# A two-layer hybrid decoder trunk: gate products and sigmoids in the q projection, LRU exponents between attention's, indexer blocks half a group forward

**Profile.** One profiled execution on the slowest core, in us unless ns is written; L12 is line 12 of the kernel. 1 busy time (PEld: TensorE's weight loads), 2 busy tenths in 40 slices (PEclk: granted clock), 3 DMA queues, 4 the chain that ended last, 5 costly groups with the idle time before them and its releaser, 6 DMA issues.

```text
span 1376.8 us, 17026 instructions
## 1 busy us (share of the span) xinstructions
PE 1297.3 (94%) x6225; PEld 1019.5 (74%) x6225; DVE 803.4 (58%) x1322; ACT 551.5 (40%) x849; POOL 98.7 (7%) x107
## 2 busy tenths in 40 slices
PE   3999996889999999999999999878999999999996
PEld 2777773676888888888867767547868888888886
DVE  3647899556753734537465589975565334344353
ACT  3733536623631413324246345554264133242331
POOL 3100001002000000000120000100200000000012
PEclk8999998998999999999989999979989999999998
DMA  9763343211334253342245434410214332333221
GB/s 314 243 204 123 123 155 120 92 47 46 107 100 150 90 164 92 106 153 93 77 139 168 138 123 156 164 48 0 93 32 137 96 103 91 93 105 91 93 76 61
DMA packets 73397, 158.56 MB, mean 115 GB/s; under 512 B 6528, under 2 KB 10872, under 8 KB 73336
## 3 DMA queue, kind: packets, MB, share of 16 engines
q1 hardware_dynamic: 59904, 108.61, 25.2%
q0 software_dynamic: 12800, 48.76, 10.6%
q10 hardware_dynamic: 632, 0.39, 0.1%
HBM read 155.64 MB, written 2.10 MB: 115 GB/s over the span
## 4 chain that ended last, share of the span: by engine, by line
PE 83%; DVE 12%; DMA 2%; issue 2%; ACT 1%; POOL 0%; POOLq 0%; DVEq 0%; SPq 0%; ACTq 0%
PE bank L634 23%; PE bank L636 23%; PE bank L635 23%; DVE idx_acc L1593 3%; DVE best L1591 3%; PE bank L679 2%; DMA first_mod<-in_w_mod_dram 2%; DVE w_lo L1407 2%; PE bank L599 2%; PE bank L537 1%; PE bank L852 1%; PE bank L832 1%; PE bank L731 1%; DVE turned_ring L1544 1%; PE bank L889 1%
## 5 line engine op out<-in xcount | busy, mean ns | idle before, releaser
L1407 DVE TENSOR_TENSOR w_lo<-w_raw,w_hi 128x1024 fp32r<-128x1024 f32 (+1 forms) x216 | 237.6, 1114 | 360.4 <-ACT w_hi L968 360.4
L968 ACT ACTIVATE w_hi<-w_raw 128x1024 fp32r<-128x1024 f32 (+1 forms) x216 | 203.7, 960 | 493.5 <-PE bank L636 491.7
L634 PE MATMUL bank<-a_hi,w_hi 128*128 128x512 f32 x896 | 370.1, 413 | 9.1 <-DVE a_lo L1449 6.2
L635 PE MATMUL bank<-a_lo,w_hi 128*128 128x512 f32 x896 | 351.9, 393 | 0.0
L636 PE MATMUL bank<-a_hi,w_lo 128*128 128x512 f32 x896 | 351.6, 392 | 0.0
L634 PEld LDWEIGHTS bank<-a_hi,w_hi 128*128 128x128 f32 x896 | 169.6, 189 | 61.5 <-issue 24.2
L634 PE MATMUL bank<-b_hi,w_hi 128*128 128x512 f32 x512 | 199.7, 390 | 0.0
L636 PE MATMUL bank<-b_hi,w_lo 128*128 128x512 f32 x512 | 199.3, 389 | 0.0
L635 PE MATMUL bank<-b_lo,w_hi 128*128 128x512 f32 x512 | 199.2, 389 | 0.0
L635 PEld LDWEIGHTS bank<-a_lo,w_hi 128*128 128x128 f32 x896 | 169.9, 190 | 39.1 <-issue 3.8
L636 PEld LDWEIGHTS bank<-a_hi,w_lo 128*128 128x128 f32 x896 | 169.6, 189 | 36.6
(11 more groups left out here) (267 smaller groups left out, 1412.7 us busy)
## 6 DMA issues: line engine op xcount, KB each, us to landing
mod_raw<-in_w_mod_dram POOLq DMA_DIRECT2D x40, 1024.0 KB, 6.0
w_raw<-in_w_up_dram SPq DMA_DIRECT2D x64, 512.0 KB, 3.7
w_raw<-in_w_down_dram SPq DMA_DIRECT2D x64, 512.0 KB, 3.7
w_raw<-in_w_in_dram SPq DMA_DIRECT2D x48, 512.0 KB, 3.7
w_raw<-in_w_out_dram SPq DMA_DIRECT2D x16, 512.0 KB, 3.8
first_mod<-in_w_mod_dram SPq DMA_DIRECT2D x4, 1024.0 KB, 19.6
first_mod<-in_w_mod_dram POOLq DMA_DIRECT2D x4, 1024.0 KB, 15.3
x_in<-in_x_dram POOLq DMA_DIRECT2D x4, 512.0 KB, 15.0
```

The costliest lines, as they stand in the source:

```text
L634: mm(o, wh, hi(kk), start=first, stop=False)
L635: mm(o, wh, lo(kk), start=False, stop=False)
L968: last = af(hi, src, ACT.Copy)
L1407: last = tt(lo, src, hi.bitcast(F32), ALU.subtract)
```

**Old kernel.**

- time, median of 3: 1375.38 us (1375.34 to 1380.4)
- profiled execution, own time: 1378.46 us
- its span: 1376.8 us
- TensorE busy: 1297.3 us (94%)
- VectorE busy: 803.4 us (58%)
- ScalarE busy: 551.5 us (40%)
- chain that ended last: PE 83%, DVE 12%, DMA 2%, issue 2%, ACT 1%

**Reference program.**

```
h = x * (1 + sc1) + sh1
q, k, v, qi, ki, wi, xr, yg = split(h @ w_in)              # 4 x 512, 512, 64, 8, 512, 512 columns
idx = sum_h relu(qi_h . ki) * wi_h;  keep the 128 best keys of each query (causal)
attn = softmax(q . k, kept keys only) @ v                    # 4 heads of 128
xc = causal_conv4(xr)
r, i = sigmoid(xc @ w_gate_a + b_a), sigmoid(xc @ w_gate_x + b_x)   # block-diagonal
a = exp(-8 * r * softplus(-lam));  u = sqrt(1 - a*a) * (i * xc)
lru = scan(h = a * h + u) * gelu(yg)
mix = concat(rms_norm(attn), rms_norm(lru)) @ w_out
x = layer_norm(alpha * x + (1 + g1) * mix)
h2 = x * (1 + sc2) + sh2
x = layer_norm(alpha * x + (1 + g2) * (relu(h2 @ w_up)**2 @ w_down))
```

**Modification.**

- The sixteen gate matmul instructions of a layer (eight products of `blk` and `xc`, two instructions each) leave their place behind yg and run inside the q group, a pair at steps 6, 12, 18 and 24; their sigmoids run on ScalarE between the weight splits for yg.
- The exponent and the tanh of the recurrence (`decay`) run one tile at a time behind attention's exponents of units 0 to 3; `lru_input` moves from units 0-3 to 2-5, the square roots from unit 5 to 6, `lru_scan` from units 6-9 to 7-10, the squares by one unit.
- The indexer's score blocks 1, 2, 3 run in xr's second half, v's first half and v's second half, instead of v's two halves and k.
- Top-k reaches other rounds at the same places: 38 instead of 45 before attention, and one or two rounds a unit instead of one in it.
- Buffers are placed elsewhere; the constant `ident_d` (identity times 1024) goes and its two uses multiply by 1024 themselves.

```diff
@@ TensorE
-                group("xr", ..., between={HALF: lambda: late_mod(l, 2)})
...
-                group("v", ..., between={
-                    **{2 * h + 1: idx_head(1, h) for h in range(IDX_HEADS)},
-                    **{HALF + 2 * h + 1: idx_head(2, h) for h in range(IDX_HEADS)}, HALF: lambda: late_mod(l, 4)})
+                group("xr", l, a_high, a_low, nothing, between={
+                    **dict(zip((19, 20, 22, 23, 25, 26, 28, 29), (idx_head(1, h) for h in range(IDX_HEADS)))),
+                    HALF - 1: turn_wi, HALF: lambda: late_mod(l, 2)})
+                group("v", l, a_high, a_low, nothing, between={
+                    **{2 * h + 1: idx_head(2, h) for h in range(IDX_HEADS)},
+                    **{HALF + 2 * h + 1: idx_head(3, h) for h in range(IDX_HEADS)}, HALF: lambda: late_mod(l, 4)})
                 group("k", l, a_high, a_low, nothing, between={
                     **dict(zip((2, 6, 11, 15), map(turn_v, range(HEADS)))),
-                    **{4 + 3 * h: idx_head(3, h) for h in range(IDX_HEADS)}, HALF + 1: lambda: late_mod(l, 6)})
+                    HALF + 1: lambda: late_mod(l, 6)})
-                group("q", l, a_high, a_low, nothing, between={HALF: lambda: late_mod(l, 8)})
+                def gate_pair(m):
+                    def run():
+                        pe.wait_ge(gate_in, l * 64 + 64)
+                        pe.wait_ge(conv_done, l * LT + (m + 1))
+                        for g, (b, name) in enumerate(((4, f"gr{m}"), (5, f"gi{m}"))):
+                            pe.wait_ge(free_s[b], uses_before(b, name, l))
+                            mm(banks[b][:, :], blk[:, g, m, :], xc[:, m, :], start=True, stop=True).then_inc(full_s[b], 1)
+                    return run
+                group("q", l, a_high, a_low, nothing, between={
+                    **{6 + 6 * m: gate_pair(m) for m in range(LT)}, HALF: lambda: late_mod(l, 8)})
...
-                pe.wait_ge(gate_in, l * 64 + 64)
-                for m in range(LT):
...
-                        mm(banks[b][:, :], blk[:, g, m, :], xc[:, m, :], start=True, stop=True).then_inc(full_s[b], 1)
@@ ScalarE
+                split_hi("yg", l, 0)
+                gate_out(0)
+                gate_out(1)
+                split_hi("yg", l, 1)
+                gate_out(2)
+                gate_out(3)
+                split_hi("yg", l, 2)
+                q_out()
+                split_hi("yg", l, PAIRS - 1)
+                slot(l, "out0", yg_out)
...
                     expo(u)
                     if u >= 1:
                         probs_turned(u - 1)
-                    if u == 5:
+                    if u < LT:
+                        decay(u)
+                    if u == 6:
@@ VectorE
-                for p, rounds_ in enumerate((4, 8, 13, 18)):
+                for p, rounds_ in enumerate((5, 10, 15, 20)):
                     topk(rounds_)
-                    idx_add(3, (2 * p, 2 * p + 1))
...
-                topk(22)
-                slot(l, "yg", (k_out, lambda: topk(28), lambda: topk(34)))
-                topk(36)
-                slot(l, "out0", (q_out, lambda: topk(41), lambda: topk(45)))
+                topk(21)
+                slot(l, "yg", (k_out, lambda: topk(26), lambda: topk(29)))
+                topk(30)
+                slot(l, "out0", (q_out, lambda: topk(34), lambda: topk(38)))
...
                 for u in range(len(UNITS)):
                     row_max(u)
-                    topk(min(45 + u + 1, 3 * per))
-                    if u < LT:
-                        lru_input(u)
-                    elif 6 <= u < 6 + LT:
-                        lru_scan(u - 6)
+                    topk(min(38 + 3 * u // 2 + 1, 3 * per))
+                    if 2 <= u < 2 + LT:
+                        lru_input(u - 2)
+                    elif 7 <= u < 7 + LT:
+                        lru_scan(u - 7)
```

More of the change, by code:

```diff
@@ L165, in trunk_kernel @@
         a_lo = sb("a_lo", [P, DK, T], F32R, a_at + 8 * K2)
-        th = sb("lru_root", [P, LT, T], F32, a_at)
-        gi = sb("lru_gate", [P, LT, T], F32, a_at + 4 * K2)
+        probs = sb("probs", [P, 3, T], F32, a_at)
         lru_a = sb("lru_a", [P, LT, T], F32, a_at + 8 * K2)
@@ L180, in trunk_kernel @@
         qi = sb("qi_rot", [P, 4, T], F32, b_at)
+        th = sb("lru_root", [P, LT, T], F32, b_at)
         attn_hi = sb("attn_hi", [P, HEADS, T], F32R, b_at)
@@ L199, in trunk_kernel @@
         xr = sb("xr", [P, LT, T + CONV - 1], F32, xr_at)
[L200 to L203, removed]
+        gi = sb("lru_gate", [P, LT, T], F32, xr_at)
+        mask_0 = sb("mask_0", [P, P], F32R)
+        ident_r = sb("ident_r", [P, P], F32R)
         ln_sq = sb("ln_sq", [P, 2, T], F32, xr_at)
@@ L215, in trunk_kernel @@
         mask = sb("mask", [P, 9 * P], F32R, acc_at)
+        root_diag = sb("root_diag", [P, 2, P], F32, acc_at)
         first_rows = sb("first_rows", [P, 2, T], F32, acc_at)
@@ L241, in trunk_kernel @@
         ident = sb("ident", [P, P])
-        ident_d = sb("ident_d", [P, P])
         ones_d = sb("ones_d", [P, P])
@@ L471, in _ @@
                              pattern=[[-1, P]], channel_multiplier=1).then_inc(p_const, 1)
[L472 to L475, removed]
             gp.memset(ones_d[:, :], 1.0 / D).then_inc(p_const, 1)
@@ L481, in _ @@
             load_stage(FIRST_STAGES - 1)
-            pool.wait_ge(p_const, 11)
+            pool.wait_ge(p_const, 9)
             def layer(l):
@@ L769, in layer @@
                         for at, f in ((8 * s - 8, first_strips), (8 * s - 6, first_cols))})
-                    pe.wait_ge(p_const, 11)
+                    pe.wait_ge(p_const, 9)
                     late_mod(l, 0)
@@ L783, in layer @@
                 last.then_inc(full_s[4], 1)
[L784 to L793, removed]
                 def idx_head(i, h):
@@ L804, in turn_v, with turn_wi @@
                     return run
+                def turn_wi():
+                    pe.wait_ge(free_s[4], uses_before(4, "kiwi", l) + 1)
+                    pe.wait_ge(free_s[4], uses_before(4, "wi", l))
+                    for n in range(TT):
+                        last = turn(banks[4][:, n * IDX_HEADS:(n + 1) * IDX_HEADS],
+                                    ring[64:64 + IDX_HEADS, ring_of("kiwi"), n * P:(n + 1) * P],
+                                    ident[64:64 + IDX_HEADS, 64:64 + IDX_HEADS])
+                    last.then_inc(full_s[4], 1)
+                group("xr", l, a_high, a_low, nothing, between={
+                    **dict(zip((19, 20, 22, 23, 25, 26, 28, 29), (idx_head(1, h) for h in range(IDX_HEADS)))),
+                    HALF - 1: turn_wi, HALF: lambda: late_mod(l, 2)})
+                late_mod(l, 3)
                 group("v", l, a_high, a_low, nothing, between={
-                    **{2 * h + 1: idx_head(1, h) for h in range(IDX_HEADS)},
-                    **{HALF + 2 * h + 1: idx_head(2, h) for h in range(IDX_HEADS)}, HALF: lambda: late_mod(l, 4)})
+                    **{2 * h + 1: idx_head(2, h) for h in range(IDX_HEADS)},
+                    **{HALF + 2 * h + 1: idx_head(3, h) for h in range(IDX_HEADS)}, HALF: lambda: late_mod(l, 4)})
                 late_mod(l, 5)
@@ L817, in layer @@
                 late_mod(l, 11)
-                pe.wait_ge(gate_in, l * 64 + 64)
-                for m in range(LT):
-                    pe.wait_ge(conv_done, l * LT + (m + 1))
-                    for g, (b, name) in enumerate(((4, f"gr{m}"), (5, f"gi{m}"))):
-                        pe.wait_ge(free_s[b], uses_before(b, name, l))
-                        mm(banks[b][:, :], blk[:, g, m, :], xc[:, m, :], start=True, stop=True).then_inc(full_s[b], 1)
                 def scores(u):
@@ L1084, in xr_out @@
                         af(xr[:, m, CONV - 1:], banks[m][:, :], ACT.Copy).then_inc(free_s[m], 1)
[L1085 to L1088, removed]
                 def idx_relu(i, heads=range(IDX_HEADS)):
@@ L1098, in idx_relu @@
                         af(rel[:, u % 2, 0:(i + 1) * P], banks[b][:, 0:(i + 1) * P], ACT.Relu).then_inc(free_s[b], 1)
+                split_hi("v", l, 0)
+                act.wait_ge(full_s[4], uses_before(4, "wi", l) + 1)
+                af(wi[:, :, :].rearrange("p t h -> p (t h)"), banks[4][:, 0:TT * IDX_HEADS], ACT.Copy,
+                   scale=IDX_HEADS ** -0.5).then_inc(free_s[4], 1)
+                split_hi("v", l, 1)
+                idx_relu(1, range(0, 4))
+                split_hi("v", l, 2)
+                idx_relu(1, range(4, 8))
+                xr_out()
+                split_hi("v", l, PAIRS - 1)
                 def yg_out():
@@ L1116, in layer @@
                 for p in range(PAIRS - 1):
-                    idx_relu(1 + p // 2, range(p % 2 * 4, p % 2 * 4 + 4))
+                    idx_relu(2 + p // 2, range(p % 2 * 4, p % 2 * 4 + 4))
                     split_hi("k", l, p)
-                idx_relu(2, range(4, 8))
+                idx_relu(3, range(4, 8))
                 v_out_first()
@@ L1124, in layer @@
```

(41 more changed lines are left out.)

**Outcome.** Run time went up by 0.68%.

The changed kernel takes 1386.34 us (median of 4 runs, 1386.13 to 1389.39) against 1375.97 us for the kernel before (median of 4): a ratio of 1.0068, 95% interval 1.005 to 1.0086. It is 0.7% slower, about 5 us a layer. The profiled execution took 1386.54 us itself, with a span of 1384.8 us. Some of the difference goes with TensorE's clock: at the same mean granted clock of 0.964, ten executions of the kernel before (of the 25 timed with the experiments) took 1378.0 to 1378.5 us and two of the changed kernel 1386.1 and 1386.5 us, 8 us more instead of the 10.4 between the medians.

What follows compares the result with a forecast made beforehand. TensorE was taken to set the pace up to yg's end; an earlier attention start against longer first units left 0 to 2 us a layer, 2 us in all, giving 1373.5 us, between 1366 and 1381.

Steps and rivals of the forecast that it cites:

- The step that failed: Start of attention: row maximum 0 moves from 227.75 to about 222 us, with exponents, tanh and 7 top-k rounds gone ahead.
- TensorE sets the pace up to yg's end: Up to the end of the gelu-gate projection: TensorE is the limit, busy 21.97 of 22 us from 178 to 200 us.
- The cost of the gate products in q: q group: TensorE has no room, so a layer's sixteen gate instructions lengthen it by about 7.9 us.
- The length from row maximum 0 to row maximum 11: Attention's first units: 30.6 us, less 4.7 of waits filled, plus 10.6 of added VectorE top-k work, gives 36.5 us.
- The strongest way to a slower end: q and xr groups: gate pair waits for sigmoids and table load, indexer for roped key; 3 us a layer, 1382 us.

**Why the prediction was wrong.**

The forecast was 1373.5 us, no real change, with 1366 to 1381 us as range; the kernel took 1386.34 us, 0.7% more than before.

The main cause: attention did not start earlier, while it got seven more top-k rounds (the indexer's selection, with which VectorE fills its gaps) to do. Attention starts with row maximum 0, VectorE's first instruction of attention's sixteen units. In the traces VectorE runs its instructions in the order in which they are written: it sat idle for about 12 us, in pieces, ahead of the roping of q (its rotation by position), while eight top-k rounds that are written behind the roping started only when the roping was done, at 213.5 us. The roping stands behind a weight split that waits for TensorE, and the gate products had put TensorE 8 us behind. So VectorE could not make the idle time up behind it: row maximum 0 came at 228.52 us in layer 0, against 227.75 before. From there to row maximum 11 attention took 36.0 us, against 30.6 us before. With the same 38 rounds all done ahead of the roping and nothing else touched, row maximum 0 came at 222.55 us and row maximum 11 at 258.57, which are the places that the forecast gave for the change (222 and 258.5). That kernel took 1380.45 us, 1.0013 times the time of the kernel before (interval 1.0004 to 1.0023), where the change took 1.0068 times.

It took several parts of the change together. With the seven rounds back ahead of attention the kernel took 1375.55 us (ratio 0.9994); with the gate products alone back behind yg, which ends q 8 us sooner, 1377.82 us (1.0005); with both back, 1370.36 us (0.9948). Undoing either one takes the loss away.

Step by step:

- The step that failed: row maximum 0 moves from 227.75 to about 222 us, because exponents, tanh and seven rounds fall away ahead of attention. They do fall away, and TensorE and ScalarE were ready at 223 to 224 us, but the forecast took rounds out of a sum and did not look where in VectorE's queue the remaining ones stand. Six of the seven were taken ahead of the roping of q, where the lengthened q group had just made room. There they gained next to nothing: the roping started at 205.78 us, against 202.89 before, and with the seven rounds put back, six of them ahead of it, at 205.94 (1.2 us later if counted from the end of the first projection, qi). Only one of the nine rounds behind the roping was taken; from the roping's start to row maximum 0 it took 22.7 us instead of 24.9. Measured: row maximum 0 at 228.52 us, 6.5 us later than forecast. Of these, 1.5 us were there already at the end of qi, where TensorE's granted clock was lower, so 5.0 us are the step's. In layer 1, counted from its first modulation products, row maximum 0 came 0.8 us earlier than before where 5.75 us were forecast, again 5.0 us short. Two layers make 10 of the 12.8 us by which the forecast missed. What the rest is was not traced. It does not seem to be the step's: the kernel with the 38 rounds ahead of the roping, with its row maxima where the forecast had them, still came out 0.3% above the forecast (1.0013 of the time before, where 1373.5 of 1375.4 us is 0.9986). The scatter of TensorE's clock, shown in the last section, is as large.
- The forecast said that TensorE sets the pace up to yg's end. That holds for yg's end itself, but in the kernel before, row maximum 0 hung on VectorE, on which the chain of waits ran from 157.0 us on. With VectorE's work cut, TensorE became the limit ahead of the roping: the chain of the changed kernel runs on TensorE and ScalarE up to 204.6 us.
- The cost of the gate products in q, forecast at 7.9 us, was right: yg ended 8.3 us later, the 1.5 us from qi taken off.
- The length from row maximum 0 to row maximum 11, forecast at 36.5 us, was right, and by its own reasoning: it took 36.0 us, VectorE's busy time in it rose by 10.3 us (24.70 to 35.03; forecast 10.6) and its idle time fell from 5.85 to 0.97 us. It took 36.0 and 36.1 us in the two runs that kept the ten rounds for attention, and 28.6 and 28.8 us in the two that left three.
- The strongest way to a slower end was named wrongly: that the second pair of gate products waits for the sigmoids of the first, and the indexer products for the roped key, 3 us a layer. The second pair did wait for the first one's sigmoid, but for 0.56 us, and TensorE was busy throughout while the moved indexer blocks ran (52.00 of 52 us from 85 to 137 us). The right rival, VectorE's order, was not among those weighed.
- The exponents and tanh between attention's showed no harm: with gate products and rounds as in the kernel before, the rest of the change made the kernel 0.52% faster (0.9948). Which part of the rest gains, the exponents, the indexer blocks or the places of the buffers, was not separated.

The Trainium skill, in "Perfetto Trace Analysis", section "Optimization Strategy", says to look at the gaps of the contended engine within its own regime and at what blocks it there. The trace agrees: VectorE's 58% of the span hid a stretch with 35.03 of 36.0 us in use, and its gaps lay in one that ended 24 us earlier, with 28.05 of 40.8 us in use. The same skill, in "ScalarE activation tables: per-element evaluation and per-set limits", section "What a function is on this engine", says that functions of one set need no table switch; the trace agrees, as exponents and tanh of the recurrence run between attention's exponents of the first units without a table load (in layer 0 one starts at 222.61 us, and the next only at 248.31, for the square roots).

**What to carry to other kernels.**

Six of the seven rounds taken off ahead of attention gained next to nothing here, because VectorE waited for TensorE at that place anyway. So count what stands in the engine's queue between its last wait and the first instruction of the next stage, not the sum of the whole stretch. When filler work is spread anew, try it ahead of such a wait, where the engine idles, and not behind it; here the order alone was worth 0.4 to 0.55% of the time (1386.34 to 1380.45 us; ratio 1.0068 to 1.0013). A part of a change that loses can hide one that gains: two parts put back turned 0.7% slower into 0.5% faster.

**What the runs showed of the hardware.**

TensorE's clock scatters the time of equal work by as much as a part of this change is worth. From the last row maximum to the first product that turns the attention tiles for out0 both kernels do the same, with 76 or 77 matmul records. The windows of this stretch, layer 0 and layer 1, first of the kernel before:

```profile
266.06:277.28 11.22, 10.01 (x77) 9.82 (x75) 2.34 (x8) 5.01 (x10) 0.00 (x0) 0.85 0.00 0
934.12:943.77 9.65, 8.44 (x77) 8.25 (x75) 2.34 (x8) 5.01 (x10) 0.00 (x0) 1.00 0.00 0
```

and of the kernel after:

```profile
271.61:281.25 9.64, 8.43 (x76) 8.24 (x74) 2.33 (x8) 5.03 (x11) 0.00 (x0) 1.00 0.00 0
939.63:952.48 12.85, 11.64 (x76) 11.45 (x75) 2.34 (x8) 5.03 (x11) 0.00 (x0) 0.73 0.00 0
```

At a granted clock of 1.00 it takes 9.65 us, at 0.85 11.22 us, at 0.73 12.85 us. In front of all four TensorE had waited between its products: from row maximum 0 to row maximum 11 it was granted 0.73 and 0.71 in the kernel before and 0.74 and 0.72 in the kernel after. So these waits alone do not tell which of the four came out slow. The 1.5 us that layer 0's qi projection lost in the profile after are of the same kind: 0.86 granted from 54 to 66.4 us against 1.00 before, while VectorE's three weight splits of that stretch started at 61.79 us against 61.95. So positions were compared from a mark within the layer, and sizes by medians of several runs.
